# Attention steps of two token tiles taken in alternation in a hybrid decoder kernel

### Which function is being tuned?

```python
def masked_softmax(s, mask):
    s = jnp.where(mask, s.astype(jnp.float32), -jnp.inf)
    m = jnp.max(s, axis=-1, keepdims=True)
    e = jnp.exp(s - m)
    d = jnp.sum(e, axis=-1, keepdims=True)
    return e / jnp.maximum(d, jnp.float32(1e-30))
...
    # per block of 128 queries; 16 heads in 4 key/value groups, head size 64
    s_s = jnp.einsum('bqghd,bqgnkd->bqghnk', qr, k_g)      # selected
    p_s = masked_softmax(s_s, m_s)
    o_s = jnp.einsum('bqghnk,bqgnkd->bqghd', p_s, v_g)
    s_w = jnp.einsum('bqghd,bkgd->bqghk', qr, kw)          # sliding
    p_w = masked_softmax(s_w, m_w)
    o_w = jnp.einsum('bqghk,bkgd->bqghd', p_w, vw)
    o = gt[..., 0:1] * o_c + gt[..., 1:2] * o_s + gt[..., 2:3] * o_w
```

### What does the change do?

The list of steps is built in another order: the first and the fourth tile are taken together, then the second and the third. Inside a pair and a group, the two branches of the one tile come first, then those of the other; so the tiles' numbers run 0 0 3 3 0 0 3 3 ..., then 1 1 2 2 ... . The output of a step looks its tile and group up in the list. Nothing else differs: the queues keep their order per loop index, the buffers and banks are the same, and so is the amount of work.

```diff
-        steps = [(t, g, b) for t in range(NT) for g in range(NG) for b in range(N_SHARED)]
+        steps = [(t, g, b) for pair in ((0, 3), (1, 2)) for g in range(NG) for t in pair for b in range(N_SHARED)]
         before = [sum(t + 1 for t, g, b in steps[:i]) for i in range(len(steps) + 1)]
...
             def out(o):
 
-                t, g = o // NG, o % NG
+                t, g = steps[N_SHARED * o][:2]
                 dve.wait_ge(s_pv, N_SHARED * (o + 1))
```

### What did one profiled run look like?

How to read it: one execution, slowest core, us unless ns; L and a number is a source line. 1 busy time by engine, 2 the same in 40 slices (tenths; PEclk the granted TensorE clock), 3 DMA queues, 4 the chain that set the end, 5 groups by cost and what they waited for, 6 DMA issues and landing times. The chain is left out here.

```text
span 1745.3 us, 17682 instructions
## 1 busy us (share of the span) xinstructions
PE 1568.0 (90%) x6788; PEld 726.7 (42%) x6788; DVE 552.8 (32%) x1412; ACT 350.1 (20%) x723; POOL 46.1 (3%) x43
## 2 busy tenths in 40 slices
PE   7999978999998999939999899996999998999970
PEld 3444444444433343325654455553444443333330
DVE  3111344212221212155263687345121212121124
ACT  2000121111110111121342577422111110111111
POOL 0000010000000000020000000010000000000002
PEclk9999988999999999969999899997999999999995
DMA  6273228999999999973310300307999999999974
GB/s 193 72 277 132 64 97 342 420 421 421 420 421 420 421 421 421 393 214 97 97 49 1 145 1 1 146 16 281 419 421 420 421 421 421 420 422 421 420 287 158
DMA packets 116244, 482.33 MB, mean 276 GB/s; under 512 B 23600, under 2 KB 50224, under 8 KB 66224
## 3 DMA queue, kind: packets, MB, share of 16 engines
q1 hardware_dynamic: 103440, 455.55, 64.8%
q10 hardware_dynamic: 10400, 17.05, 2.6%
q0 software_dynamic: 2304, 8.39, 1.3%
HBM read 457.62 MB, written 23.33 MB: 276 GB/s over the span
## 5 line engine op out<-in xcount | busy, mean ns | idle before, releaser
L797 PE MATMUL ps<-raw,e_xT 128*64 128x512 f32 x2080 | 466.2, 594 | 47.2 <-DMA raw<-in_expert_w_up 47.2
L797 PEld LDWEIGHTS ps<-raw,e_xT 128*64 128x64 f32 x2080 | 156.2, 137 | 347.9 <-issue 347.4
L877 DVE TENSOR_TENSOR e_hid<-e_sg,ps 64x512 f32<-64x512 f32 x65 | 44.1, 679 | 637.8 <-ACT e_sg L844 637.8
L821 PE MATMUL ps<-raw,e_hT 128*64 128x512 f32 x1040 | 237.5, 598 | 0.0
L407 PE MATMUL ps<-c_hT,raw 128*128 128x512 f32 x384 | 165.0, 592 | 0.2 <-ACT c_hT L350 0.2
L844 ACT ACTIVATE e_sg<-ps 64x512 f32<-64x512 f32 x65 | 38.7, 596 | 467.6 <-PE ps L797 467.6
L771 PE MATMUL ps<-m_xhi,e_pick 128*128 128x512 f32 x276 | 118.9, 431 | 9.6 <-DVE e_pick L859 9.6
L821 PEld LDWEIGHTS ps<-raw,e_hT 128*64 128x64 f32 x1040 | 68.9, 136 | 122.3 <-issue 111.4
L1409 PE MATMUL ps<-a_spare,raw 128*128 128x512 f32 x256 | 113.6, 600 | 1.5 <-ACT a_spare L1116 1.5
L771 PE MATMUL ps<-m_xlo,e_pick 128*128 128x512 f32 x276 | 111.5, 404 | 0.0
L407 PEld LDWEIGHTS ps<-c_hT,raw 128*128 128x128 f32 x384 | 72.9, 190 | 91.7 <-issue 91.4
(11 more groups left out here) (218 smaller groups left out, 1270.5 us busy)
## 6 DMA issues: line engine op xcount, KB each, us to landing
raw<-in_expert_w_gate SPq DMA_DIRECT2D x130, 1024.0 KB, 27.2
raw<-in_expert_w_up SPq DMA_DIRECT2D x130, 1024.0 KB, 27.3
raw<-in_expert_w_down SPq DMA_DIRECT2D x130, 1024.0 KB, 27.5
slots_y<-e_ysb ACTq DMA_DIRECT2D x130, 128.0 KB, 6.8
raw<-in_conv_w_in SPq DMA_DIRECT2D x12, 1024.0 KB, 10.3
raw<-in_w_kv SPq DMA_DIRECT2D x6, 1024.0 KB, 7.4
raw<-in_conv_w_out SPq DMA_DIRECT2D x1, 4096.0 KB, 19.0
slots_y<-c_zero SPq DMA_DIRECT2D x16, 256.0 KB, 13.0
```

What stands on the lines that cost most here:

```text
L797: mm = pe.matmul(ps_gu[C - C * i:2 * C - C * i, :], xT[:, q % 2, k, u * C:(u + 1) * C], ring(m, L, p)[:, kk * F:(kk + 1) * F], start=(k == ...
L821: mm = pe.matmul(ps_y[c % 2][n * C:(n + 1) * C, :], hT[:, 2 * h + kk, :], ring(m, L, p)[:, kk * D + n * 512:kk * D + (n + 1) * 512], start ...
L877: dve.tensor_tensor(hid[:], sg[:], ps_gu[0:C, :], ALU.mult).then_inc(s_hid, 1)
```

### How fast was the old version?

| | |
|---|---|
| Time, median of 3 runs | 1748.86 us (1748.4 to 1750.69) |
| Profiled execution | 1747.27 us, span 1745.3 us |
| Busy over the span: PE, DVE, ACT | 1568.0, 552.8, 350.1 us |
| Mean granted TensorE clock | 0.959 |
| Attention stage | about 965 to 1115 us of the span |

### What did the forecast say?

In the attention stage TensorE was taken to bound the fourth tile, a chain of scores, minima and exponentials the first. 5 us won and 12 us lost gave about +7 us: 1756 us, range 1744 to 1765.

### Faster or slower?

New time over old: 1.0037, so close to no change.

The changed kernel takes 1754.74 us (median of 6 runs, 1752.72 to 1756.64), the kernel before 1748.35 us in the runs beside it (1747.09 to 1750.69): a ratio of 1.0037, 95% interval 1.0026 to 1.0047, so it is 6.4 us slower. The spans of the two profiled executions differ by 1751.4 - 1745.3 = 6.1 us.

The account below looks back on a forecast made before the run.

Parts of the forecast that it names:

- At most 9 us to win from tile one: Attention stage, first tile: about 26 us against 17 us of TensorE work at full clock; 5 us of the 9 won.
- A stall of 3.5 us in each of four rounds: Second large step, tiles one and four alternating: round 20.4 us, TensorE needs 16.9; 14 us lost, less 2 at ends.
- Tiles two and three lose about 1 us a round: Attention stage, alternation of tiles two and three: about 1 us lost a round, 4 us, before a quarter comes off.
- The sum: Whole kernel: 5 us won at the start, 12 us lost by alternating tiles, about 7 us slower.
- The strongest case against: Whole kernel faster, about 1741 us, if the denser start keeps full clock and switches cost under 1 us each; chance 0.22.

### Why was the prediction right, and which terms were off?

**The main cause.** The changed kernel is 6.4 us slower because TensorE loses about 2.4 us in each of the four rounds in which two steps of tile one (one block of keys) and two of tile four (four blocks) follow one another: a round takes 19.7 us for 17.3 us of work, and two rows of scores wait 0.58 and 1.37 us in it. TensorE takes transposes two steps and products three steps late. So when the second large step is on, it has that step's scores, but only a small step's transposes and products, to work on. The next scores of each pair of heads wait for the exponentials of the step before, since they use the same PSUM banks, and these wait for minima that stand in VectorE's queue behind about 2 us of scaling and a copy of 0.68 us. In a run of tile-four steps alone the same chain is hidden, because TensorE then has large transposes and products to do (3.17 us a half step, no wait).

Two runs show it. With the copy given to ScalarE, which was idle there, and nothing else changed, each round became about 0.6 us shorter, the attention stage went from 155.5 to 152.8 us and the kernel took 1751.06 us, 2.8 us less than with the change by the ratios to the kernel before. With the order inside every second group turned round, so that small and large steps come in fours and the large steps are entered twice instead of four times, the stage took 150.7 us and the kernel 1748.84 us (4.5 us less by the ratios), against 150.2 us for the stage in the kernel before. No run changed how many steps late TensorE takes its transposes and products; that part is read from the order of its queue and from where the waits stand.

**The prediction, step by step.** It forecast 1756 us (1744 to 1765), slower as the likeliest case; 1754.74 us was measured.

- *At most 9 us to win from tile one, held back by a chain of scores, minima and exponentials; 5 of them won.* The 5 came out about right, the reading below it did not, so that some luck is in it. In the kernel before, tile one took 23.6 us (964.98 to 988.62) where the forecast extrapolated 26, and its eight steps hold 18.4 us of TensorE work by the 2.30 us of a step at full clock, where the forecast estimated 17: 5.2 us were there to be won, not 9. Nor did the chain hold it back for most of that time. From 974 to 982 us TensorE's row is busy for 4.00 of 4 us in both windows, at a granted clock of 0.50 (of the two levels 1.2 and 2.4 GHz, the lower), and no score waits; a step took 4.02 us there.

  With the change the clock still falls at about 969 us, after the same two small steps with waits of about 0.7 us before their scores, but it is back at about 972.2 us, once tile four's scores have come, where before it came back at about 982.3 us. An estimate of the win from these rows: some 10 us less at the lower clock, at 4.02 us for 2.30 us of work, are 4.4 us, and waits of 1.9 us before later scores of tiles one and two give way to one of 0.75 us, together about 5.5 us. What is left over from the sums is about the same: with tiles one and four alone in alternation the stage was 3.1 us longer than before, with four losses of 2.4 us in it, so about 6.5 us were won in that run, and about 6 in that of the change. No run took this win by itself.

  The Trainium skill, "TensorE: Matmul & The Clock Gate", section "The HAM clock gate (the 'warmup' mystery)", describes the lower clock as the default that activity releases. With the change the windows agree; in the kernel before, 8 us in which TensorE's row has no gap stand at the lower clock, so there they bear it out less plainly.
- *A stall of 3.5 us in each of four rounds, 14 us, cut to about 9 for the ends and for counting every wait in full.* The mechanism was right, the size per round too high: 19.7 us a round for 20.4 forecast, 17.3 of work for 16.9. So 2.4 us each, 9.6 us in sum, and the cut came out about right. In the place itself the count was close: from the second large step's first scores to the small step's second pair it took 7.9 us (994.11 to 1001.97) for about 8 forecast, with 5.9 us of TensorE work for 5.5. The order of VectorE's queue was the right thing to follow by hand. The forecast named the right step (the second large one) but tied the wait to the small step behind it; with four large steps in a row it stood before the third large one, and leaving the large steps cost nothing.
- *Tiles two and three lose about 1 us a round, 4 us, cut to 3.* This term was too large. In the steady state their round takes 17.75 us (1057.92 to 1075.67) for 17.6 us of work. Alternated alone, with tile one first and tile four last, they gave 1748.33 us, a ratio of 1.0008 (0.9999 to 1.0017), no difference that can be told. Behind the other pair they cost 1.8 us in the profiled executions, 0.9 of it at the end of the stage, where TensorE waits 0.94 us for copies that ScalarE makes behind the last exponentials. In the middle of the stage their scores show no wait: there TensorE has enough work to cover the chain.
- *The sum.* About 9.6 us lost in four rounds and 1.8 us by the inner pair, less the 6 us won, is about the 5.3 us by which the stage grew; the 6 us are what this sum leaves over, so it is no proof of its terms, but the estimate of 5.5 us stands beside it. The other 1 us of the 6.4 is not placed; the interval of the measured difference, 4.5 to 8.2 us, holds 5.3 as well.
- *The strongest case against, a clock that stays at full and switches under 1 us each, about 1741 us.* Half of it came: the clock was back early. The switches at 2.4 us were what refuted it.

The Trainium skill, "Perfetto Trace Analysis", section "Optimization Strategy", says that interleaving regimes whose most-contended engine differs may improve performance. Here a tile that at full clock leaves TensorE waiting now and then was mixed with one that keeps it busy throughout; about 6 us were won and about 11 us given back, so this case shows a loss. The queues here run two and three steps late, and a small step's thin work falls due beside a large step's long chain.

### What carries over to other kernels?

When steps of unequal size are mixed in a pipeline whose engines work on different steps at once, count for each step what each queue holds in that very step, not what the steps hold in sum: the large step's chain meets the small step's leftovers. Enter the large steps as seldom as possible (with every second group turned round, 2.4 us for each entry saved), and take what need not stand in the queue ahead of the chain's next operation to an engine that is idle there (0.68 us moved, about 0.6 us won each time). Sizes that differ little, two and three blocks here, could be alternated in the middle of the stage at no measurable cost; at its end the alternation cost 0.9 us.

### What did the runs show of the hardware?

In the kernel before, TensorE's row is busy for 4.00 of 4 us in both windows from 974 to 982 us, and yet the granted clock there is 0.50: a row without gaps is no sign of the full clock, so the clock has to be read beside it. With the change it was back at 1.00 by about 972.2 us. The moment of the fall also differs between runs that begin with the same steps: the window 966 to 970 us had 0.83 in the kernel before and 1.00 with only the inner pair alternated, where tile one then took 23.1 instead of 23.6 us. Differences of half a microsecond in this stage were therefore not read as effects.
